# Expert weights of a mixture-of-experts trunk loaded into more places ahead of the layer's attention end, and the last expert pair of layer 1 added by one-hot products on TensorE

**Profile.** The page is one execution under the profiler, slowest core; times in us unless marked ns, Lnnn a source line. Parts: engine busy times, 40 slices in busy tenths (PEclk is TensorE's granted clock), DMA queues, the critical chain, the costliest instruction groups (busy, mean ns, idle before and its releaser), DMA issues.

```text
span 1375.9 us, 17720 instructions
## 1 busy us (share of the span) xinstructions
PE 1206.5 (88%) x7087; PEld 787.5 (57%) x7087; DVE 472.5 (34%) x1000; ACT 381.2 (28%) x785; POOL 114.0 (8%) x138
## 2 busy tenths in 40 slices
PE   7999999899999777778999998798999999787783
PEld 6999887667644223224879984473686543233231
DVE  2652117657620000002921108626667300000015
ACT  4022324741022111112232316733421121111114
POOL 0000003000011111100200110000000011111100
PEclk9999998799899999999999978998999899999996
DMA  8132232711799999986321406165204999999943
GB/s 329 48 107 92 69 100 74 255 56 46 307 415 424 425 425 426 425 376 232 118 92 47 175 14 199 50 215 186 65 31 178 426 421 424 425 426 426 426 178 120
DMA packets 100882, 318.99 MB, mean 232 GB/s; under 512 B 23214, under 2 KB 56126, under 8 KB 76490
## 3 DMA queue, kind: packets, MB, share of 16 engines
q1 hardware_dynamic: 87866, 287.63, 53.5%
q0 software_dynamic: 12944, 30.36, 5.7%
HBM read 302.23 MB, written 31.44 MB: 243 GB/s over the span
## 4 chain that ended last, share of the span: by engine, by line
PE 56%; DMA 24%; DVE 12%; ACT 4%; issue 2%; SPq 1%; DVEq 0%; POOLq 0%; ACTq 0%
DMA weight_ring<-in_w_up_dram 21%; PE ps L837 9%; PE ps L839 8%; PE ps L838 8%; PE ps L1117 7%; PE ps L1137 3%; PE ps L816 2%; DVE work L2643 2%; DMA work<-stream_rows,ints 1%; DVE small L2649 1%; SPq L504 1%; PE ps L858 1%; PE ps L1200 1%; PE ps L1571 1%; PE ps L1598 1%
## 5 line engine op out<-in xcount | busy, mean ns | idle before, releaser
L2438 DVE TENSOR_TENSOR work<-ps,work 128x256 f32<-128x256 f32 x32 | 13.6, 425 | 422.4 <-ACT work L1879 422.4
L1117 PE MATMUL ps<-expert_weights,work 128*64 128x512 f32 x480 | 120.5, 620 | 29.5 <-DMA expert_weights<-in_w_up_dram 29.5
L1117 PE MATMUL ps<-weight_ring,work 128*64 128x512 f32 x512 | 119.0, 610 | 30.0 <-DMA weight_ring<-in_w_up_dram 30.0
L839 PE MATMUL ps<-mix_cols_r,weight_ring_r 128*128 128x272 f32 x352 | 103.4, 294 | 0.0
L1117 PEld LDWEIGHTS ps<-weight_ring,work 128*64 128x64 f32 x512 | 40.2, 139 | 106.5 <-issue 77.6
L1117 PEld LDWEIGHTS ps<-expert_weights,work 128*64 128x64 f32 x480 | 37.7, 141 | 101.2 <-issue 57.3
L838 PE MATMUL ps<-weight_ring_r,mix_cols_r 128*128 128x384 f32 x256 | 86.9, 339 | 0.0
L1879 ACT ACTIVATE work<-ps 128x256 f32<-128x256 f32 x32 | 12.3, 383 | 254.9 <-PE ps L1117 254.9
L1889 ACT ACTIVATE work<-ps,small 128x512 f32<-128x512 f32 x64 | 40.5, 683 | 124.4 <-PE ps L1137 120.5
L839 PEld LDWEIGHTS ps<-mix_cols_r,weight_ring_r 128*128 128x128 f32 x352 | 67.9, 193 | 0.0
L1137 PE MATMUL ps<-expert_weights,work 128*64 128x512 f32 x240 | 58.7, 599 | 9.4 <-DVE work L2440 6.1
(11 more groups left out here) (479 smaller groups left out, 2299.8 us busy)
## 6 DMA issues: line engine op xcount, KB each, us to landing
weight_ring<-in_w_up_dram SPq DMA_DIRECT2D x64, 1024.0 KB, 17.8
expert_weights<-in_w_up_dram SPq DMA_DIRECT2D x56, 1024.0 KB, 18.2
mix_cols<-in_w_down_dram SPq DMA_DIRECT2D x32, 1024.0 KB, 21.2
expert_weights<-in_w_down_dram SPq DMA_DIRECT2D x30, 1024.0 KB, 19.9
weight_ring<-in_w_in_a_dram SPq DMA_DIRECT2D x8, 1536.0 KB, 6.4
weight_ring<-in_w_kv_shared_dram SPq DMA_DIRECT2D x4, 1536.0 KB, 8.7
expert_weights<-expert_rows SPq DMA_DIRECT2D x6, 1024.0 KB, 9.0
weight_ring<-in_w_o_dram SPq DMA_DIRECT2D x3, 1536.0 KB, 7.2
```

Of the source, the lines that this page charges most:

```text
L839: return mm(o, a_lo, b_r, start=False, stop=(k == KD - 1))
L1117: last = mm(bank(0, rows=(t.start, t.stop)), xgT[:, k, t], up[j][:, k, :], start=(k == 0), stop=(k == KD - 1))
```

**Timings so far.**

- time, median of 3 runs: 1373.71 us (1372.46 to 1375.36)
- span of the profiled execution: 1375.9 us
- TensorE matmul busy: 1206.5 us (88%)
- VectorE, ScalarE, GpSimd busy: 472.5, 381.2, 114.0 us
- DRAM read, written: 302.23 MB, 31.44 MB

**Reference program.**

```python
def hierarchical_moe(x, w_group, b_group, w_route, b_route, w_up, w_down):
    t = x.reshape(B * L, D)
    g_idx = jnp.argmax(t @ w_group + b_group, axis=-1)          # one group of 4
    ...
    top_v, top_i = lax.top_k(e_sel, TOP_K_IN_GROUP)             # two experts of its 8
    top_w = jax.nn.softmax(top_v, axis=-1) * g_w
    ...
    for g in range(N_GROUPS):
        up = jnp.einsum('td,edf->tef', t, w_up[g])              # w_up  (2, 4, 8, 1024, 512)
        gate, val = jnp.split(up, 2, axis=-1)
        hid = jax.nn.silu(gate) * val * comb[:, g, :, None]
        out = out + jnp.einsum('tef,efd->td', hid, w_down[g])   # w_down (2, 4, 8, 256, 1024)
    return out

# in each layer l of trunk():
x = layer_norm(DEEPNORM_ALPHA * x + mixed @ w_o[l], ln1_g[l], ln1_b[l])
x = layer_norm(DEEPNORM_ALPHA * x + hierarchical_moe(x, ...), ln2_g[l], ln2_b[l])
```

**Modification.**

- Half tables of expert 5's up weights get two places of their own (over the memory keys and values, and over constants that are dead by then), and the down weights of expert 4 one place in both layers. The two halves of expert 5's up weights and the down weights of expert 1 are issued before the wait on `wo_mm`; they wait on the memory attention's products instead. The places freed by the first pairs are then refilled in whole pairs.
- The parameters of the last norm of a layer are loaded behind its last expert weights, where they were among the first pairs.
- Each layer has its own `ys` table. Layer 1's is filled with zeros by GpSimd's DMA queue early in the program (1088 rows of 4 KB).
- In layer 1 the last pair is not scattered: `ys` is loaded once 15 pairs have landed. GpSimd builds one-hot matrices from the last pair's token numbers, and TensorE multiplies them with the last pair's rows, adding these to the two rows of each token in PSUM (tiles 2 to 4) or giving them alone (tiles 0 and 1, whose other rows VectorE adds ahead).
- The product that lists the rows of the extra rounds comes before the last pair.

```diff
@@ -56,8 +57,8 @@
 CW = 0
 for _name, _w in (("ident", P), ("tri", P), ("strict", P), ("ones", P), ("iota", P), 
                   ("decay", RH * P), ("qdecay", RH * P), ("kdecay", RH), ("decay_s", RH * NS), ("qdecay_s", RH * NS),
-                  ("kdecay_s", 2 * RH), ("causal", P), ("causal_s", NS), ("tri_s", NS), ("batch_s", 60),
-                  ("token", 2 * NT), ("target", 2 * NT), ("valid", NT), ("steps", 4), ("mem_head", 2 * MH), ("block_s", DB * NS),
+                  ("kdecay_s", 2 * RH), ("block_s", DB * NS), ("causal", P), ("causal_s", NS), ("tri_s", NS), ("batch_s", 60),
+                  ("token", 2 * NT), ("target", 2 * NT), ("valid", NT), ("steps", 4), ("mem_head", 2 * MH),
                   ("fox_head", FH), ("turn", NE), ("first", NE), ("stack", NS)):
     CONST[_name] = (CW, CW + _w)
...
@@ -169,7 +170,7 @@
         ps = ctx.enter_context(nc.psum_tensor("ps", [P, 8 * 512], F32))
         xs = [nc.dram_tensor(f"stream_rows{l}", [TOK, D], F32, kind="Internal").ap() for l in range(LAYERS)]
         minus_sums = nc.dram_tensor("minus_sums", [FH, SEQ], F32, kind="Internal").ap()
-        ys = nc.dram_tensor("expert_rows", [2 * TOK, D], F32, kind="Internal").ap()
+        ys = [nc.dram_tensor(f"expert_rows{l}", [2 * TOK, D], F32, kind="Internal").ap() for l in range(LAYERS)]
 
         def view(t, at, *shape, rows=(0, P)):
             n = int(np.prod(shape))
...
 
-        WU_NEXT, WD_NEXT = view(x_cols_t, 0, KD, 512), [view(ln_t, 0, 2, D), view(mem_kv_t, 0, 2, D)]
+        WU_NEXT, WD_NEXT = view(x_cols_t, 0, KD, 512), view(ln_t, 0, 2, D)
+
+        WU_HALVES = [view(mem_kv_t, 0, KD // 2, 512), view(const_t, CONST["decay"][0], KD // 2, 512)]
+        assert CONST["decay"][0] + 2048 <= CONST["block_s"][1]
 
         xg, yb = view(work, 4832, D), view(work, D, D)
...
-        squares = view(work, 0, D)
+        squares = view(work, 2 * D, D)
+        select = view(work, 0, NT, P)
+        rows_more = view(const_t, CONST["decay"][0], D)
+        zero_rows = view(big, 11264, D)
         RB = 0
         rl = view(work, RB, NT, 40)
...
@@ -509,35 +517,37 @@
                 sp.dma_start(WD[b], w_down[l].rearrange("g e (p k) f -> p (g e) k f", p=P)[:, bass.ds(e, 1)]
                              .rearrange("p a k f -> p (a k) f")).then_inc(S(f"down_in{b // 2}"), 16)
 
-            def third_pair(l, to_up, to_down, j):
-                sp.dma_start(to_up, w_up[l].rearrange("g e (p k) f -> p (g e) k f", p=P)[:, 4 + j]).then_inc(S("third_in"), 16)
-                if j:
-                    up_weights(l, 4, 0, (0,))
-                    sp.wait_ge(S("down_done"), PAIRS * l + 1)
-                sp.dma_start(to_down, w_down[l].rearrange("g e (p k) f -> p (g e) k f", p=P)[:, 4 + j]) \
-                    .then_inc(S("third_in"), 16)
+            def up_of(l, e, k):
+                return w_up[l].rearrange("g e (p k) f -> p (g e) k f", p=P)[:, e, k]
+
+            def early_experts(l):
+
+                sp.wait_ge(S("small_out"), (32, 96)[l])
+                sp.wait_ge(S("mp_o"), ST * (l + 1))
+                for half in range(2):
+                    sp.dma_start(WU_HALVES[half], up_of(l, 5, slice(4 * half, 4 * half + 4))).then_inc(S("third_in"), 16)
+                sp.wait_ge(S("ms_l"), DB // 2 * (l + 1))
+                down_weights(l, 1, 1)
+
+            def down_of(l, e, to, landed):
+                sp.dma_start(to, w_down[l].rearrange("g e (p k) f -> p (g e) k f", p=P)[:, e]).then_inc(S(landed), 16)
 
             def next_experts(l):
                 s = PAIRS * l
-                if l:
-                    sp.wait_ge(S("small_out"), 96)
-                third_pair(l, WU_NEXT, WD_NEXT[l], 0)
-                if l:
-                    ln_params(3)
+                sp.dma_start(WU_NEXT, up_of(l, 4, slice(0, KD))).then_inc(S("third_in"), 16)
+                down_of(l, 4, WD_NEXT, "third_in")
                 sp.wait_ge(S("up_done"), s + 1)
-                third_pair(l, WU[1], WD[1], 1)
+                up_weights(l, 4, 0)
+                sp.wait_ge(S("down_done"), s + 1)
+                down_of(l, 5, WD[1], "third_down")
                 down_weights(l, 8, 0)
                 sp.wait_ge(S("up_done"), s + 2)
                 up_weights(l, 3, 1)
                 sp.wait_ge(S("down_done"), s + 2)
                 for b in (2, 3):
                     down_weights(l, 4 + b, b)
-                sp.wait_ge(S("up_done"), s + 3)
-                up_weights(l, 4, 0, (1,))
                 sp.wait_ge(S("down_done"), s + 3)
                 down_weights(l, 9, 1)
-                if l == 0:
-                    ln_params(1)
                 sp.wait_ge(S("up_done"), s + 4)
                 up_weights(l, 5, 1)
                 sp.wait_ge(S("down_done"), s + 4)
...
 
+                early_experts(l)
                 sp.wait_ge(S("wo_mm"), 10 * (l + 1))
                 up_weights(l, 0, 0)
-                for b in range(2):
-                    down_weights(l, b, b)
+                down_weights(l, 0, 0)
                 sp.wait_ge(S("rt_mm"), NT * (l + 1))
                 up_weights(l, 1, 1)
...
                             down_weights(l, r * 4 + b, b)
-                sp.wait_ge(S("lists"), l + 1)
+                ln_params(2 * l + 1)
+                sp.wait_ge(S("places"), 5 * l + 5)
                 more = sp.value_load(lists[0:1, 16:17], min_val=0, max_val=MORE)
                 with sp.If(more > 0):
                     with sp.Fori(0, more) as x:
@@ -575,17 +586,18 @@
                                      [:, bass.ds(e, 1)].rearrange("p a k f -> p (a k) f")) \
                             .then_inc(S(f"more_w{l}"), 16)
                     sp.wait_ge(S("rows_done"), l + 1)
-                sp.wait_ge(S("down_done"), PAIRS * (l + 1))
+                if l == 0:
+                    sp.wait_ge(S("down_done"), PAIRS)
 
             def expert_rows(l, i):
                 if i == 0:
-                    sp.wait_ge(S("y_out"), 16 * PAIRS * (l + 1))
+                    sp.wait_ge(S("y_out"), 16 * (PAIRS * (l + 1) - l))
                     sp.wait_ge(S("rows_done"), l + 1)
                 if l == 0 and i >= 2:
                     sp.wait_ge(S("yg_used"), i - 1)
                 n = ROWS[i]
                 to, landed = (yg[i % 2], f"yg_in{i % 2}") if l == 0 else (yg1[i], f"yg_in{i}")
-                sp.dma_start(to[0:n], ys.rearrange("(j t) d -> t j d", j=2)[P * i:P * i + n]).then_inc(S(landed), 16)
+                sp.dma_start(to[0:n], ys[l].rearrange("(j t) d -> t j d", j=2)[P * i:P * i + n]).then_inc(S(landed), 16)
 
...
+                    if l and i == 4:
+                        for t in range(NT):
+                            last = nc.gpsimd.tensor_scalar(select[:, t], C("iota"), last_token, float(-P * t), ALU.subtract,
+                                                           ALU.is_equal)
+                        last.then_inc(S("select"), 1)
+                    if l and i == PAIRS - 1:
+                        break
                     pool.wait_ge(S("y_ev"), s + i + 2)
-                    scatter(slot_to[:, i:i + 1], S("y_out"))
+                    scatter(l, slot_to[:, i:i + 1], yb, S("y_out"))
                 more = pool.value_load(lists[0:1, 16:17], min_val=0, max_val=MORE)
                 with pool.If(more > 0):
...
             mem_outputs(0)
+            nc.gpsimd.memset(zero_rows, 0.0).then_inc(S("pool_zero"), 1)
+            pool.wait_ge(S("pool_zero"), 1)
+            for n in range(0, 2 * TOK, P):
+                pool.dma_start(ys[1][n:min(n + P, 2 * TOK)], zero_rows[0:min(P, 2 * TOK - n)]).then_inc(S("ys_zero"), 16)
+            pool.wait_ge(S("ys_zero"), 16 * YS_PIECES)
             pool.wait_ge(S("tables"), 48)
             pool.wait_ge(S("rope_ev"), 12)
...
-                lo = CONST["decay"][0]
                 for _ in range(n):
-                    mm(bank(b), ident, const_t[:, lo:lo + 512], start=True, stop=True)
+                    mm(bank(b), ident, const_t[:, 0:512], start=True, stop=True)
 
             def cols_of(p, i):
 
...
-                up, down = [WU[2 * q], WU[2 * q + 1]], [WD[2 * q], WD[2 * q + 1]]
+                up = [[w[:, k, :] for k in range(KD)] for w in (WU[2 * q], WU[2 * q + 1])]
+                down = [WD[2 * q], WD[2 * q + 1]]
                 if third:
-                    up[0], down[0] = WU_NEXT, WD_NEXT[l]
+                    up = [[WU_NEXT[:, k, :] for k in range(KD)], [WU_HALVES[k // 4][:, k % 4, :] for k in range(KD)]]
...
                         t = slice(SLOTS * j, SLOTS * j + SLOTS)
-                        last = mm(bank(0, rows=(t.start, t.stop)), xgT[:, k, t], up[j][:, k, :],
+                        last = mm(bank(0, rows=(t.start, t.stop)), xgT[:, k, t], up[j][k],
                                   start=(k == 0), stop=(k == KD - 1))
                 last.then_inc(S("up_done"), 1)
...
                     keep_clock(2, 3)
-                if not third:
+                if third:
```

(98 more changed lines are left out.)

**Estimate beforehand.** Bounds: expert weight streams at the DMA limit and layer 1's serial tail. Two layers give 16 us, the tail 12, zeros cost 1: 27 us, or 1346.7 us, range 1338 to 1357.

**After the run.** The edit saved 1.1% of the run time.

The changed kernel takes 1354.26 us (median of 20 runs, 1344.91 to 1365.71), the kernel before 1370.84 us beside it (20 runs). The ratio is 0.9888, 95% interval 0.9864 to 0.9912: 15.4 us faster at 1370.84 us, where 27 us were forecast. The two medians alone differ by 16.6 us; the ratio leaves out two slow runs of the changed kernel. The profiled execution of the changed kernel took 1357.19 us with a span of 1355.5 us.

What follows compares the result with a forecast made beforehand.

Steps and rivals of the forecast that it cites:

- The stream sets the end of a stage, and idle DMA time ahead of it is free: Expert stages: weights stream at the DMA limit, 419 GB/s; 3 MB a layer moves into the idle stretch before, at 42 and 44 GB/s.
- 7.5 us for 3.15 MB in each layer, less 2 us in which the engines run dry: Each expert stage: early loads save 7.5 us at 419 GB/s; fewer loads free to issue in the first three pairs cost about 2 us.
- 2.5 us for 1 MB of norm parameters: Each layer's weight stream: moving the norm parameters, 1 MB, to its end saves another 2.5 us.
- 12 us in the tail: Layer 1's tail: scatter goes, row load moves under the last pair; 36 us falls to near 24, giving 12 us.
- The 24 us of the forecast: Layer 1's tail after the change: one-hot products under 2 us, five tiles at 3.9 us each, a start of about 4 us.
- the forecast of 4 us: Layer 1's tail: the start that goes with the five tiles of adds and norms, about 4 us.
- The table of zeros, free to 1 us: Filling the table with zeros, 4.5 MB, falls where the DMA engines are mostly idle; cost taken as free to 1 us.
- The strongest rival, a stream that runs dry by more than was loaded ahead: First pairs: short of free places, stream runs dry beyond the early loads, zeros delay the retention: 1377 us; slower given 0.02.

**Why the prediction was right in direction and too large in size.**

The cause of the measured gain: 11.5 of 15.1 us come from the stream of expert weights, 6.6 us in layer 0 and 5.0 in layer 1, and 3.6 from the tail of layer 1. With the three early loads of each layer issued late, the stages were 3.9 and 2.5 us longer and the kernel went from 0.9888 to 0.9959 of the time before. With the tail alone put back it went from 0.9888 to 0.9912, a difference within the noise; the tail was 1.7 us longer then. The measured 1354.26 us lies inside the forecast range of 1338 to 1357 us only because that range is wide: the forecast gain of 27 us was 10 to 12 us too large, and most of this is one step, the tail.

- **The stream sets the end of a stage, and idle DMA time ahead of it is free: right but for the last pair.** The early loads of layer 0 fall in 276 to 300 us, where the DMA engines now move 181 GB/s, and its stage began at 350.5 us, within the 345.6 to 353.2 of all profiles. But in layer 0 the stage no longer ends with a wait for weights: TensorE last waited for them in the pair before the last.
- **7.5 us for 3.15 MB in each layer, less 2 us in which the engines run dry: the dry time was undersized.** 5.5 us net were forecast, and issuing the same loads late cost 3.9 and 2.5 us. The DMA share fell to 0.81 and 0.91 in two windows of 10 us in layer 0 and to 0.79 and 0.84 in two of layer 1: at least 2.8 and 3.7 us. The stream now catches up before the first pair gives back its place. About 1 us a layer of the difference stays unexplained. A candidate that no run tried is the product that lists the rows of the extra rounds: it takes TensorE 2.4 us and stands ahead of the last pair now. In layer 0 TensorE went from it through the last pair's up products without a wait for weights, in layer 1 with one of 0.17 us.
- **2.5 us for 1 MB of norm parameters: right in layer 0, open in layer 1.** Put back among the first pairs they made the stages 3.1 and 1.0 us longer. The second value is within the spread of the profiles. In both layers the load filled a stretch in which the engines are partly dry without it.
- **12 us in the tail: the step that failed.** It gave 3.6. The sum had the five tiles of adds and norms start 4 us after the last pair's scaled rows, and left the one-hot products, under 2 us, out of its 24 us; the trace shows 15.0 us, from 1312.53 to the first norm operation at 1327.51. These are 3.4 us of waiting for the rows of tile 2, which land at 1315.98; 6.0 us of sums of tile 2; 2.5 us of one-hot products and adds; and 3.0 us of ScalarE's statistics. The five tiles after that took 17.6 us, 1.9 less than forecast.

The diff showed the failed step, and I did not read it as an order. The sums of tile 2 stand ahead of the wait for the last pair in TensorE's program, and it kept that order: the products that need only the last pair, whose rows were ready at 1312.53 us, started at 1321.85, behind sums that had waited for the slowest load. I took the load as hidden under the last pair, but it can start only when the scatter of the pair before has landed, and that scatter took 7.62 us beside the weights where 3.19 us had been read from an idle moment. The Trainium skill states in "DMA: Bandwidth & Descriptors", section "Issuing engines are not separate DMA queues", that transfers of all issuing engines run on the same 16 DMA engines and interleave. The traces agree: three kernels that scatter beside the last weights took 7.6 to 7.8 us for it, and the two scatters into idle DMA engines 3.19 and 3.51.

With only the order of TensorE's work turned round, the tail took 28.26 us instead of 32.62, about half of the 8.6 us that were missing to 24. With five unused products in TensorE's idle time it took 29.77 us, the sums of tile 2 falling from 6.03 to 3.67 us, which is what the halved clock had cost. The two overlap, as with the order turned the sums took 3.60 us too, and they were not tried together. Each is read from one timeline; the whole times do not resolve them. The change had also taken out unused products that the kernel before ran while it waited for the rows. That is no part of the miss: there they ended 4.9 us ahead of the sums, which took 6.39 us. The 24 us of the forecast were not reached by any kernel: even in the turned order 7.6 us pass before the first norm operation, 3.3 us until VectorE is through with its own two tiles, 1.3 us of adds and 3.0 us of statistics, of which the forecast of 4 us had left out about half.

- **The table of zeros, free to 1 us: in line with the trace.** The changed kernel reaches layer 0's stage at 350.5 us, the kernel before at 353.0, both within the spread of the profiles; the fill ran at 72 to 90 us, where the DMA share was 0.93 at first and TensorE was busy throughout in both. The kernel without the fill was not run.
- **The strongest rival, a stream that runs dry by more than was loaded ahead: its mechanism is there, but too small.** The engines lost 3 to 4 us a layer, against 7.5 us loaded ahead.

**What to carry to other kernels.**

Loading further ahead pays only until the stream catches up with the first place that is given back; compare the time at which the stream will have loaded every free place with the time at which the first pair is done with its weights, and look at the DMA share there. When a result is no longer passed through DRAM, see what stands ahead of its consumer in that engine's program: work that waits for a slower load belongs behind it. And take the time of a small transfer from a moment as busy as the one it will run in.

**What the runs showed of the hardware.**

The granted clock fell to 0.50 (1.2 GHz) when TensorE idled for 4.8 us ahead of the sums of tile 2; these windows are the changed kernel's:

```profile
1310.00:1312.00 2.00, 1.16 (x6) 0.14 (x2) 1.24 (x2) 0.73 (x2) 0.00 (x0) 1.00 1.04 424
1312.00:1314.00 2.00, 0.00 (x0) 0.00 (x0) 1.92 (x2) 1.97 (x3) 0.00 (x0) 0.98 1.01 410
1314.00:1316.00 2.00, 0.01 (x1) 0.05 (x1) 1.74 (x2) 0.05 (x1) 0.00 (x0) 0.50 0.99 381
1316.00:1318.00 2.00, 2.00 (x3) 0.97 (x4) 0.00 (x0) 0.00 (x0) 0.00 (x0) 0.50 0.26 78
...
1320.00:1322.00 2.00, 2.00 (x5) 0.87 (x4) 0.00 (x0) 0.00 (x0) 0.00 (x0) 0.82 0.00 0
1322.00:1324.00 2.00, 2.00 (x7) 0.81 (x6) 0.92 (x2) 0.00 (x0) 0.00 (x0) 1.00 0.00 0
```

The eight sums then took 6.03 us, against 3.60 at the full clock (2.4 GHz). The Trainium skill says in "TensorE: Matmul & The Clock Gate", section "Part 1: The HAM clock gate", that the throttled state is the default and activity releases it. The trace agrees here: no matmul ran from 1312 to 1314 us before the clock fell, it rose again with TensorE busy from 1315.98 us, and with unused products in the gap it stayed at 1.00.

Less expected was that the clock also fell while TensorE was listed busy without a break. With the order turned round it went from 1.00 to 0.50 at 1317 us, in the sums of tile 4 (32 rows by 32 columns of weights instead of 128 by 128), with TensorE busy since 1300.25 us. With eleven unused products it fell to 0.50 in the same place, at 1340 us. With five unused products, and in the changed kernel itself, it stayed at 1.00 there and the same sums took 3.62 us. What tells these apart was not tried.

The stretches outside the expert stages spread most between profiles. The first stage began at 345.6 to 353.2 us in eight profiles, and 410.1 to 420.6 us lay between the two stages, while the stage of layer 0 ranged only over 272.4 to 273.3 us in the five kernels that load it alike.
